# RWKV projection: gate ahead of value, value kept in its buffer, bonus sums as two rounded products

## What was changed

The last two projections change places: gate is the third, value the fourth (weights are laid out in that order). The gate's sigmoid, its product and its store move into the third stage. In the fourth, VectorE reads the value from the buffer into which ScalarE empties PSUM, and the reload of the value from DRAM is gone. The product for the bonus is split: ScalarE copies it to a rounded high part, VectorE subtracts to get the rounded rest, and the sum is two matmuls of type fp32r with a rounded copy of the ones. The last block's bonus is copied out of PSUM and multiplied by the value afterwards, in one instruction. Waits and numbers of slabs follow; the parts left out are those renumberings.

```diff
+        g.head_ones_r = ctx.enter_context(nc.sbuf_tensor("head_ones_r", [P, P], F32R))
...
-RWKV_MATS = (("decay", 4, 1), ("rate", 5, 1), ("key", 1, NB), ("receptance", 0, NB), ("value", 2, NB), ("gate", 3, NB))
+RWKV_MATS = (("decay", 4, 1), ("rate", 5, 1), ("key", 1, NB), ("receptance", 0, NB), ("gate", 3, NB), ("value", 2, NB))
...
+    prod_low = [g.extra_r[:, 0:T], g.big_r[0][:, 0, :]]
+    prod_high = [g.big_r[1][:, 4 + 3 * i, :] for i in range(2)]
...
-            def load_v(b):
-                sp.wait_ge(stored[b % 2], 16 * (9 + b // 2))
-                if b >= 2:
-                    sp.wait_ge(bonus_ok, CH * (b - 1))
-                else:
-                    sp.wait_ge(xs_ok, 3 * NB + 3 * b + 5)
-                sp.dma_start(tiled(back[b % 2][2]), blocks(b, A_V)).then_inc(v_in[b % 2], 16)
...
+                if GATE < n <= VAL:
+                    store_gate(n - GATE - 1)
...
             def sums(b, c):
+                if b == c == 0:
+                    pe.wait_ge(ones_ok, 1)
                 if c == 0:
-                    pe.wait_ge(p_ok, b + 1)
+                    pe.wait_ge(p_low_ok, b + 1)
                 bank_free(("sum", b, c))
-                pe.matmul(g.ps[:, bank(("sum", b, c)), 0:CW], g.head_ones[:, :], prod[b % 2][:, chunk(c)], start=True, stop=True).then_inc(sum_mm, 1)
+                out = g.ps[:, bank(("sum", b, c)), 0:CW]
+                pe.matmul(out, g.head_ones_r[:, :], prod_high[b % 2][:, chunk(c)], start=True, stop=False)
+                pe.matmul(out, g.head_ones_r[:, :], prod_low[b % 2][:, chunk(c)], start=False, stop=True).then_inc(sum_mm, 1)
...
             def copy_out(n):
...
-                if n >= KEY + 2:
+                if n in (VAL, VAL + 1):
+                    act.wait_ge(silu_st[b % 2], 64)
+                elif n >= VAL:
+                    act.wait_ge(stored[n % 2], 16 * (NB + b // 2))
+                    act.wait_ge(bonus_ok, CH * (b - 1))
+                elif n >= KEY + 2:
                     act.wait_ge(stored[n % 2], 16 * (n // 2 - 1))
...
             for b in range(NB):
                 if b < NB - 1:
                     for c in range(CH):
                         rates(NB + b + 1, c)
                         if b == c == 0:
-                            high_slab_of(GATE + 1)
-                gate(b)
+                            high_slab_of(VAL + 1)
+                act.wait_ge(p_ok, b + 1)
+                A.copy(prod_high[b % 2], prod[b % 2]).then_inc(p_high_ok, 1)
+                copy_out(VAL + b)
...
             def bonuses(b, c):
                 dve.wait_ge(sum_mm, CH * b + c + 1)
-                if c == 0:
-                    dve.wait_ge(v_in[b % 2], 16 * (b // 2 + 1))
                 if c == 0 and b >= 2:
                     dve.wait_ge(bonus_st[b % 2], 16 * (b // 2))
-                V.tensor_tensor(bonus[b % 2][:, chunk(c)], g.ps[:, bank(("sum", b, c)), 0:CW], back[b % 2][2][:, chunk(c)],
-                                op=ALU.mult).then_inc(bonus_ok, 1)
+                out, sums = bonus[b % 2][:, chunk(c)], g.ps[:, bank(("sum", b, c)), 0:CW]
+                if b == NB - 1:
+
+                    V.tensor_copy(out, sums).then_inc(bonus_ok, 1)
+                    return
+                if c == 0:
+                    dve.wait_ge(copied, copies(VAL + b))
+                V.tensor_tensor(out, sums, evac[b % 2][:, chunk(c)], op=ALU.mult).then_inc(bonus_ok, 1)
...
+            def low_products(b):
+                dve.wait_ge(p_high_ok, b + 1)
+                V.tensor_tensor(prod_low[b % 2], prod[b % 2], prod_high[b % 2], op=ALU.subtract).then_inc(p_low_ok, 1)
...
+                        def gate_between(k):
+                            if k == 2:
+                                gated(NB - 2)
+                        transition(m + 1, gate_between)
+                        gated(NB - 1)
                     continue
                 if m == 5:
                     if b:
                         rate_sums(b)
                     weighted_keys(b)
                     if b:
-                        gated(b - 1)
                         high_slab_of(n + 1)
                     products(b)
                     if b:
                         for c in range(CH):
                             bonuses(b - 1, c)
+                    low_products(b)
                     continue
                 if b:
                     high_slab_of(n + 1)
+                if m == 4 and b:
+                    gated(b - 1)
...
             for c in range(CH):
                 bonuses(NB - 1, c)
-            gated(NB - 1)
             dve.wait_ge(bonus_ok, CH * NB)
-            dve.wait_ge(silu_ok, NB)
+            dve.wait_ge(copied, copies(W_RWKV - 1))
+            V.tensor_tensor(bonus[1], bonus[1], evac[1], op=ALU.mult).then_inc(last_ok, 1)
```

More of the change, by code:

```diff
@@ L420, in phase_rwkv_project @@
     rate_sb = [g.x[:, 4 + i, :] for i in range(2)]
-    back = [[g.big[1][:, 2 + 3 * i + k, :] for k in range(3)] for i in range(2)]
+    back = [[g.big[1][:, 2 + 3 * i + k, :] for k in range(2)] for i in range(2)]
     prod = [kk[1], g.big[0][:, 0, :]]
+    prod_low = [g.extra_r[:, 0:T], g.big_r[0][:, 0, :]]
+    prod_high = [g.big_r[1][:, 4 + 3 * i, :] for i in range(2)]
     half_mu, rest_mu = [g.stage[:, i, D:D + 48] for i in range(2)]
@@ L432, in phase_rwkv_project @@
     first = [0, 1, 2, 10, 18, 26]
-    KEY, RCP, VAL, GATE = first[2:]
-    raw = lambda n: g.slab[:, n % 2] if n < GATE + 2 else g.big[0][:, 3 + n % 2, 0:D]
+    KEY, RCP, GATE, VAL = first[2:]
+    copies = lambda n: n + 1 if n < GATE else n + 1 - NB
+    raw = lambda n: g.slab[:, n % 2] if n < VAL + 2 else g.big[0][:, 3 + n % 2, 0:D]
     turned = [first[m] + i for m in (3, 4, 5) for i in range(2)]
@@ L438, in phase_rwkv_project @@
     V, A = nc.vector, nc.scalar
-    rates_in = dict(zip([*range(RCP + 3, RCP + 7), *range(VAL + 1, VAL + 5), VAL + 6], range(NB + 1)))
-    rates_in.update({GATE + b: NB + b + 1 for b in range(NB - 1)})
+    rates_in = dict(zip([*range(RCP + 3, RCP + 7), *range(GATE + 1, GATE + 5), GATE + 6], range(NB + 1)))
+    rates_in.update({VAL + b: NB + b + 1 for b in range(NB - 1)})
     ring = []
@@ L469, in phase_rwkv_project @@
         rate_st = [sem(f"rate_stored{c}") for c in range(2)]
-        slab_in, stored, kk_st, silu_st, bonus_st, kr_in, v_in = [
+        slab_in, stored, kk_st, silu_st, bonus_st, kr_in = [
             [sem(f"{n}{i}") for i in range(2)]
-            for n in ("slab_in", "stored", "kk_stored", "silu_stored", "bonus_stored", "kr_in", "v_in")]
+            for n in ("slab_in", "stored", "kk_stored", "silu_stored", "bonus_stored", "kr_in")]
+        last_ok, p_high_ok, p_low_ok = sem("last_ok", "p_high_ok", "p_low_ok")
+        ones_ok = sem("ones_ok")
         block = ctx.enter_context(nc.Block())
@@ L479, in slab @@
             def slab(n):
-                if n >= GATE + 2:
+                if n >= VAL + 2:
                     sp.wait_ge(low_ok, n - WSLOTS - KEY)
-                    if n < GATE + 4:
+                    if n < VAL + 4:
                         sp.wait_ge(xs_ok, 3 * NB + 4 + n % 2)
@@ L513, in store_bonus @@
             def store_bonus(b):
-                sp.wait_ge(bonus_ok, 3 * (b + 1))
+                if b < NB - 1:
+                    sp.wait_ge(bonus_ok, CH * (b + 1))
+                else:
+                    sp.wait_ge(last_ok, 1)
                 sp.dma_start(g.bonus[b], bonus[b % 2]).then_inc(bonus_st[b % 2], 16)
@@ L549, in _ @@
             for n in range(1, W_RWKV):
-                if 2 < n <= GATE:
+                if 2 < n <= VAL:
                     slab(n + 1)
-                elif n > GATE and n + 2 < W_RWKV:
+                elif n > VAL and n + 2 < W_RWKV:
                     slab(n + 2)
@@ L557, in _ @@
                     store_kk(n - RCP + NB - 3)
-                if n == VAL + 5:
+                if n == GATE + 5:
                     load_up(1)
-                if n == GATE:
+                if GATE < n <= VAL:
+                    store_gate(n - GATE - 1)
+                if n == VAL:
                     load_kr(0)
-                    load_v(0)
-                    slab(GATE + 2)
+                    slab(VAL + 2)
                     load_kr(1)
-                    load_v(1)
-                elif n > GATE:
-                    b = n - GATE
+                elif n > VAL:
+                    b = n - VAL
                     if b + 1 < NB:
                         load_kr(b + 1)
-                    store_gate(b - 1)
-                    if b + 1 < NB:
-                        load_v(b + 1)
                     store_bonus(b - 1)
@@ L576, in _ @@
             store_bonus(NB - 1)
-            store_gate(NB - 1)
             for s in range(2):
@@ L637, in slab @@
                 pe.wait_ge(low_ok, n - 2)
-                if n > GATE + 1:
-                    pe.wait_ge(silu_ok, n - GATE - 1)
+                if GATE <= n - 2 < VAL:
+                    pe.wait_ge(silu_ok, n - 2 - GATE + 1)
```

(62 more changed lines are left out.)

## What the kernel has to compute

```python
def rwkv_mixer(h, p, j, s0):
    xx = 0.5 * (prev + nxt) - h
    xs = h[:, :, None, :] + xx[:, :, None, :] * p['rwkv_mu'][j]
    rkvg = jnp.einsum('bsmd,mde->bsme', xs[:, :, :4], p['rwkv_w_in'][j])
    r, k, v, g = ...
    ...                                    # icl: two sigmoid rates per token and channel
    k_dir = k[:, :, None] * (1.0 + (icl - 1.0) * p['rwkv_k_a'][j])
    ...                                    # the scan over tokens reads r, decay, k, v, kk, icl
    bonus = (jnp.sum(r_h[:, :, None] * k_h * p['rwkv_r_k'][j], axis=-1, keepdims=True)
             * v_h[:, :, None]).sum(axis=2).reshape(b, s, D_INNER)
    out = ((y + bonus) * jax.nn.silu(g)).astype(h.dtype)
    return out @ p['rwkv_w_out'][j], s_final
```

## The kernel as it stood

| what | before |
|---|---|
| time, median of three runs | 4671.87 us (4656.68 to 4672.97) |
| profiled execution: time, span | 4673.16 us, 4671.4 us |
| busy over the span: PE, PE weight load, DVE, ACT | 91%, 78%, 58%, 40% |
| gate stage of layer 0, 570 to 600 us: PE busy, DMA share, traffic | 29.38 of 30 us, 0.96, 307 GB/s |
| the same stage, 600 to 634 us: PE busy, granted PE clock, DMA share | 28.72 of 34 us, 0.90, 0.49 |

### One profiled run, no edit

One profiled execution on the slowest core, in us unless ns is written; L12 is line 12 of the kernel. 1 busy time (PEld: TensorE's weight loads), 2 busy tenths in 40 slices (PEclk: granted clock), 3 DMA queues, 4 the chain that ended last, 5 costly groups with the idle time before them and its releaser, 6 DMA issues. The chain is left out here.

```text
span 4671.4 us, 137481 instructions
## 1 busy us (share of the span) xinstructions
PE 4250.5 (91%) x61184; PEld 3661.8 (78%) x61184; DVE 2695.2 (58%) x4665; ACT 1887.9 (40%) x3496; POOL 4.6 (0%) x10
## 2 busy tenths in 40 slices
PE   6999978999997899999998999889999789999978
PEld 2888867888885799666667899877988678888858
DVE  5433657777775643355556433466435577777755
ACT  5333325554544531355554000154333255555542
POOL 0000000000000000000000000000000000000000
PEclk9999989999999899899999999989999899999989
DMA  7444763333325221100000222112447733333341
GB/s 296 150 125 125 243 203 98 87 98 83 98 71 199 75 68 52 51 1 1 1 15 23 96 94 68 59 50 82 122 138 213 241 93 84 97 92 89 85 184 64
DMA packets 543467, 480.78 MB, mean 103 GB/s; under 512 B 30368, under 2 KB 501664, under 8 KB 535200
## 3 DMA queue, kind: packets, MB, share of 16 engines
q1 hardware_dynamic: 411040, 405.91, 27.6%
q10 hardware_dynamic: 131840, 66.07, 4.9%
HBM read 337.94 MB, written 128.71 MB: 100 GB/s over the span
## 5 line engine op out<-in xcount | busy, mean ns | idle before, releaser
L649 PE MATMUL ps<-big_r,stage_r 128*128 128x384 f32 x2976 | 639.9, 350 | 15.4 <-DVE big_r L910 13.9
L649 PEld LDWEIGHTS ps<-big_r,stage_r 128*128 128x128 f32 x2976 | 522.5, 190 | 70.2 <-issue 25.3
L2510 PE MATMUL ps<-big_r,w_out 128*128 128x384 f32 x2304 | 418.0, 341 | 36.2 <-DVE w_out L2626 35.8
L2510 PEld LDWEIGHTS ps<-big_r,w_out 128*128 128x128 f32 x2304 | 407.6, 191 | 44.8 <-DVE w_out L2626 38.9
L649 PE MATMUL ps<-big_r,w_slab_r 128*128 128x384 f32 x1488 | 340.9, 336 | 0.0
L370 PE MATMUL ps<-big_r,stage_r 128*128 128x384 f32 x1536 | 311.0, 337 | 13.8 <-DVE big_r L357 13.8
L2232 DVE TENSOR_REDUCE extra<-ps 128x1 f32<-128x1152 f32 (+1 forms) x144 | 177.7, 1235 | 204.9 <-PE ps L2137 204.9
L370 PEld LDWEIGHTS ps<-big_r,stage_r 128*128 128x128 f32 x1536 | 269.6, 188 | 29.3 <-issue 26.7
L1493 ACT COPY arena<-ps 128x512 f32<-128x512 f32 x288 | 168.9, 586 | 255.3 <-PE ps L1296 254.5
L649 PEld LDWEIGHTS ps<-big_r,w_slab_r 128*128 128x128 f32 x1488 | 267.6, 189 | 0.0
L1647 DVE COPY_PREDICATED arena<-arena,ps 128x128 f32<-128x128 uint32 x720 | 193.0, 325 | 121.2 <-PE ps L1284 120.2
(11 more groups left out here) (259 smaller groups left out, 8076.0 us busy)
## 6 DMA issues: line engine op xcount, KB each, us to landing
w_slab<-in_w SPq DMA_DIRECT2D x138, 512.0 KB, 3.7
arena<-scan_in SPq DMA_DIRECT2D x144, 320.0 KB, 3.8
arena<-scan_in SPq DMA_DIRECT2D x288, 128.0 KB, 3.8
scan_in<-x_resid ACTq DMA_DIRECT2D x48, 576.0 KB, 4.3
arena<-scan_in SPq DMA_DIRECT2D x48, 576.0 KB, 7.2
arena<-scan_in SPq DMA_DIRECT2D x144, 192.0 KB, 4.3
arena<-in_w_ada SPq DMA_DIRECT2D x24, 1024.0 KB, 6.0
x_resid<-in_w_ada SPq DMA_DIRECT2D x24, 1024.0 KB, 4.9
```

The costliest lines, as they stand in the source:

```text
L649: mm = pe.matmul(g.ps[:, 3 * s + c, 0:CW], w[:, k * P:(k + 1) * P], x[:, k, chunk(c)], start=k == i == 0, stop=k == NB - 1 and i == 2)
L2510: mm = pe.matmul(g.ps[:, bank(i, b), 0:wide[i]], w[:, b, k * P:(k + 1) * P], r, start=k == j == 0, stop=k == NB - 1 and j == 2)
```

## Forecast, written ahead of the run

The prediction took TensorE as the bound in the fourth stage of both RWKV layers (29.38 of 30 us busy), DMA close behind at 0.96; 16 + 12 - 3 = 25 us saved gave 4646 us, range 4630 to 4664.

## On the chip

The edit hardly moved the run time (+0.36%).

The changed kernel took 4688.3 us against 4668.6 us, medians of 12 runs each: a ratio of 1.0036 (95% interval 1.0027 to 1.0044), slower. (The quotient of these two medians is 1.0042, inside the interval; the text goes by the ratio.) The profiled execution's span is 4687.7 us against 4671.4 us, 16.3 us more.

What follows compares the result with a forecast made beforehand.

Steps and rivals of the forecast that it cites:

- the gate store a stage ahead: Fourth stage of both RWKV layers: moving this store earlier, with the value reload dropped, should shrink the DMA backlog behind the stall.
- The sure term: Fourth-stage bonus sums: two rounded matmuls replace one full-precision, 0.33 us less each, 24 sums a layer, two layers, about 16 us.
- mostly off the path: Added ScalarE copy and VectorE subtraction per block, about 1.2 us each, with a gated product gone from VectorE's busy stage.
- The second term: TensorE's fourth-stage stall on late keys and receptances, plus slow matmuls after it: 17 us if removed in both layers, about 12 expected.
- the DMA backlog: Held to be behind the fourth-stage stall; should shrink as one of seven 576 KB transfers per block goes and gate store moves.
- The price set for the gate product: Gated product now inside the third transition, on the path: 1 to 1.5 us a layer, 3 us lost in all.
- The way to slower: ScalarE waits for products before emptying value banks; late reload holds TensorE about 3 us in 14 slabs: 42 us, giving 4698.

## Afterwards

### Why the prediction was wrong

The forecast was 4646 us, faster: 16 us won by shorter sums and 12 us by a stall that goes, 3 us lost. The kernel became 0.36% slower, and the time lies outside the range.

The main cause is a queue order that the forecast did not look at. In the traces SyncE issues its transfers in the order of the program, and one that must wait holds back those behind it. With the gate as third projection, the store of its last block stands ahead of the first reload of keys and receptances for the bonus, and that store waits for a product that VectorE makes only after the change of projection, at 502.5 us in the first RWKV layer. The reload was issued at 503.0 us in place of 482.6 us; VectorE waited 8.5 us for it, TensorE 9.1 us in the first RWKV layer and 7.6 us in the last at the first bonus sum, where it had not waited before, and after that it ran at about half its pace, in the first layer at a granted clock of 0.50 for 9 us. This one slab lost 12.3 us in the first layer and 12.5 us in the last. With the first two reloads, and the weight load between them, put ahead of that store, the first reload was issued at 481.5 us and the ratio to the kernel before fell from 1.0036 to 1.0001: some 8.9 us a layer of that slab's loss went. With the first reloads, and the loads behind them, held back in the kernel before, that kernel went to 1.0073 and showed the same wait. The forecast had spoken of "the gate store a stage ahead" only as traffic that leaves the busy stage, and not of what stands behind it; it gave a late start of the reload no cost. This cause alone does not turn the forecast into a gain: with it repaired the kernel is only level with the one before. In that run the slab was still 3.4 to 3.5 us longer than before the change, for a reason that stays open, and the two gains forecast were smaller than reckoned.

"The sure term", 16 us from two rounded matmuls in place of one float32 matmul for each of 48 sums, was right for the instruction and wrong for the stage. The pair did take 0.32 us less. But a steady slab, one of those in the middle of the stage where no load is late, became only about 0.2 us shorter, 17.28 to 17.08 us, where three sums should have given 0.97 us. The split puts a subtraction of 1.36 us, and a wait of 0.6 us for ScalarE's copy, into VectorE's round from the last bonus product of a block to the first of the next, and TensorE then waits 0.68 us a slab for a bank. With the subtraction and that wait left out and TensorE's work the same, a steady slab took 16.32 us. The forecast called the subtraction "mostly off the path", as a gated product leaves VectorE's work in that stage; but the order in which the subtraction must come puts it on the path. Measured against the changed kernel with unsplit sums (ratio 1.0053), the whole split is worth about 8 us in place of 16, a size only, as the intervals overlap.

The second term, 12 us from a stall of TensorE in the seventh of the eight slabs that "the DMA backlog" was said to make, came only in small part, as the cause was mistaken. Dropping the value reload took 9.4 MB off the DMA, and the stall stayed at 4.7 us in the first layer (5.6 us before); the slab with the stall became 2.4 us shorter there and 1.6 us in the last layer. In both kernels the reload of the block concerned is issued right behind some 11 us of loads for the scan phase, on the same queue. With these loads two blocks later, and as many bytes moved, the stall was gone; the ratio fell from 1.0036 to 1.0020, by a little less than the intervals can settle. That the kernel before has the same stall for the same reason is read from the order of its queue; it was not tried there.

The price set for the gate product inside the change of projection, 3 us for two layers, cannot be told from these traces: over the stretch around that change, from the last rate product of the third stage to the third of the fourth, the first layer lost 0.8 us and the last 0.3 us, but in kernels that have the same code there, the stretch took from 37.0 to 40.8 us.

The way to slower that was named had the right first step, a late reload, and the wrong rest: it had ScalarE's wait for the products hold TensorE in each of 14 slabs. The long wait comes at the first bonus sum of each layer, and it stays, at 6.8 us in the first layer and 10.7 us in the last, when ScalarE's copy and its wait are taken out.

The Trainium skill, page "FP8 and Floating Point Precision", section "TensorE Precision Notes", says that a true FP32 matmul takes four passes through the array. The trace agrees: 0.68 us for a float32 sum against 0.173 us for a rounded matmul of the same shape, 3.9 times.

### What to carry to other kernels

When work moves to another stage, list for each engine that issues transfers what now stands ahead of what: a store that waits for a late result holds back every load behind it, however early the load's own buffer is free. A shorter matmul is worth its time only if no other engine's round closes through it; add the new instructions to that round, in their order, before counting. And a wait for a DMA beside a high DMA share is not yet a bandwidth limit: look first at when the transfer was issued.

### What was not expected of the hardware

The same late reload cost different amounts in the traces: VectorE's longest wait for it in layer 0 was 8.5, 9.0, 9.1 and 11.5 us in four kernels that issue it in the same place, and TensorE's wait at the first sum 6.8 to 12.6 us over both layers. Over both layers of these kernels the first product began 8.1 to 11.1 us after the reload was issued; why this differs stays open. Experiments on a kernel with such a wait in it measure other effects of a few microseconds poorly in the total; the steady slabs repeat within 0.05 us and show them.
